# Request order of weights and cache pieces, pieces of four sequences, and four staging tiles in an eight-core decoder-layer kernel

**Trace summary.** How to read it: one execution, slowest core, us unless ns; L and a number is a source line. 1 busy time by engine, 2 the same in 40 slices (tenths; PEclk the granted TensorE clock), 3 DMA queues, 4 the chain that set the end, 5 groups by cost and what they waited for, 6 DMA issues and landing times.

```text
span 2225.3 us, 33390 instructions; the slowest of 8 cores (2202.3 to 2225.3 us)
## 1 busy us (share of the span) xinstructions
PE 2096.6 (94%) x13034; PEld 1110.7 (50%) x13264; DVE 831.7 (37%) x1232; ACT 484.5 (22%) x963; POOL 164.7 (7%) x311
## 2 busy tenths in 40 slices
PE   4999999999999889899899999999999999999978
PEld 2444555555555456655444434444555555555433
DVE  3434677753222116242701423324042423333216
ACT  2332447650000005424501010011100000000013
POOL 0000000000000000101011111110000000100000
PEclk8999999999999999999999999999999999999989
DMA  9424148788557872999478987988477676777334
GB/s 231 152 80 76 29 82 187 170 192 189 105 100 133 174 133 41 168 174 154 83 128 156 162 152 138 166 151 152 73 134 126 105 138 110 123 124 126 53 86 170
DMA packets 61224, 290.72 MB, mean 131 GB/s; under 512 B 7184, under 2 KB 10768, under 8 KB 39440
## 3 DMA queue, kind: packets, MB, share of 16 engines
q0 software_dynamic: 44208, 226.54, 59.1%
q1 hardware_dynamic: 16864, 62.03, 8.4%
HBM read 494.48 MB, written 20.59 MB: 231 GB/s over the span
## 4 chain that ended last, share of the span: by engine, by line
PE 85%; DMA 6%; DVE 4%; issue 3%; ACT 2%; DVEq 0%; SPq 0%; ACTq 0%; POOL 0%; POOLq 0%
PE PS L379 41%; PE PS L1198 12%; PE PS L440 5%; PE PS L428 5%; PE PS L789 3%; PE PS L1165 2%; PE PS L913 2%; PE PS L882 2%; DMA RX<-xs 2%; DMA SL<-w_xqt 2%; PE PS L1023 1%; DMA RX<-xprev 1%; PE PS L850 1%; PE PS L707 1%; DMA mvo<-Sf 1%
## 5 line engine op out<-in xcount | busy, mean ns | idle before, releaser
L379 PE MATMUL PS<-RH,SL 128*128 128x512 bf16 (+2 forms) x4903 | 898.0, 339 | 22.9 <-DMA SL<-w_up 14.8
L379 PEld LDWEIGHTS PS<-RH,SL 128*128 128x128 bf16 x5008 | 438.0, 98 | 466.5 <-issue 30.7
L1198 PE MATMUL PS<-SL,RA 128*128 128x512 bf16 x1185 | 269.2, 383 | 9.5 <-DVE RX L2074 6.9
L2014 DVE TENSOR_TENSOR RA<-MKV,PS 128x512 bf16<-128x512 f32 (+1 forms) x112 | 61.4, 597 | 555.5 <-PE PS L379 546.1
L2074 DVE TENSOR_TENSOR RX<-RX,PS 128x512 f32<-128x512 f32 x340 | 231.9, 687 | 89.9 <-PE PS L1198 69.4
L1198 PEld LDWEIGHTS PS<-SL,RA 128*128 128x128 bf16 x1216 | 117.8, 99 | 150.9 <-issue 19.2
L1546 ACT ACTIVATE MKV<-PS 128x512 f32<-128x512 f32 (+1 forms) x112 | 51.9, 527 | 644.0 <-PE PS L379 630.6
L428 PE MATMUL PS<-RH,SL 128*128 128x512 bf16 (+2 forms) x790 | 136.3, 323 | 3.0 <-DVE RA L1772 0.8
L789 PE MATMUL PS<-SL,RA 128*128 128x512 bf16 x563 | 126.1, 383 | 5.9 <-DVE RX L1870 5.0
L428 PEld LDWEIGHTS PS<-RH,SL 128*128 128x128 bf16 x816 | 67.6, 97 | 62.9 <-issue 1.4
L789 PEld LDWEIGHTS PS<-SL,RA 128*128 128x128 bf16 x576 | 56.5, 99 | 72.7 <-issue 8.2
(11 more groups left out here) (219 smaller groups left out, 1852.4 us busy)
## 6 DMA issues: line engine op xcount, KB each, us to landing
SL<-w_in POOLq DMA_DIRECT2D x24, 1024.0 KB, 12.0
SL<-w_gate POOLq DMA_DIRECT2D x22, 1024.0 KB, 11.7
SL<-w_up POOLq DMA_DIRECT2D x22, 1024.0 KB, 13.3
SL<-w_down POOLq DMA_DIRECT2D x20, 1024.0 KB, 12.5
RA<-ck POOLq DMA_DIRECT2D x32, 512.0 KB, 9.7
RA<-cv POOLq DMA_DIRECT2D x32, 512.0 KB, 9.3
RX<-xp SPq DMA_DIRECT2D x13, 1024.0 KB, 7.7
RA<-w_gs POOLq DMA_DIRECT2D x20, 512.0 KB, 5.7
```

The source lines that it names most:

```text
L379: ins = pe.matmul(psf(k, b0 + i, n), w[:, kc, 128 * c:128 * c + 128], src[:, kc, t0:t0 + n], start=kc == 0, stop=kc == KC - 1)
L1198: ins = pe.matmul(psf(k, down_bank(n)), k.hid[:, g % 2, k_, 128 * t:128 * t + 128], w[:, k_, co:co + 512], start=k_ == 0, stop=k_ == 3)
L2014: dve.tensor_tensor(out=k.hid[:, g % 2, i % 4, t0:t0 + n], in0=k.gsb[:, t0:t0 + n], in1=psf(k, 3 + b, n), op=ALU.mult).then_inc(*S["v_hid" ...
```

**Timings so far.**

- time, median of 3 (lowest, highest): 2230.04 us (2228.75, 2323.38)
- the profiled execution: 2226.89 us, span 2225.3 us on the slowest core; the eight cores 2202.3 to 2225.3 us
- TensorE matmuls busy: 2096.6 us (94%)
- VectorE, ScalarE, GpSimd busy: 831.7, 484.5, 164.7 us
- granted TensorE clock, mean of this core: 0.983 of full speed
- chain that ended last: PE 85%, DMA 6%, DVE 4%, issue 3%, ACT 2%
- first 56 us: TensorE busy 27.8 us, DMA share 0.95, 232 GB/s
- 1000 to 1560 us (cross-attention, samples beside): TensorE busy 535.6 us, DMA share 0.83
- 2100 to 2225 us (last FFN group, final norm): TensorE busy 98.5 us, granted clock 0.91
- matmuls on cached keys, on cached values: 256 of 256 columns, 128 of 512 columns
- longest wait of TensorE for the first weight block: 4.6 us, at 16.5 to 21.1 us

**Task.**

```python
# x: prompt and sample tokens, D = 2048
z = rmsnorm(x) @ w_in                      # q k v g | bg cg hin
x = x + concat(silu(g) * groupnorm(retention(q, k, v, state)),
               bg * conv3(cg * hin)) @ w_out
mk, mv = rmsnorm(mem) @ w_mk, rmsnorm(mem) @ w_mv        # prompt only, both are outputs too
q = rmsnorm(x) @ w_xq                      # 4 heads of 512
p = softmax(q @ mk.T * 512**-0.5)          # 256 memory tokens
x = x + (p @ mv) @ w_xo                    # samples: mk, mv are cache_mem_k, cache_mem_v (inputs)
x = x + (silu(rmsnorm(x) @ w_gate) * (rmsnorm(x) @ w_up)) @ w_down    # 5632 hidden
y = rmsnorm(x)
```

**Patch.** The plan of the sample units becomes a string of counts for each step; the sort of the two request streams goes by the step in which the buffer comes free, then by stream, and the requests for the two last `w_down` blocks are an entry of that order instead of standing behind the last piece. At the start the second weight block waits for the third tile of x, and the first `w_mv` blocks wait for the first residual tiles. A cache piece holds four sequences and half of the depth (keys) or half of the memory tokens (values), with the host layout to match. Staging goes from two tiles to four. One softmax turn moves by one unit.

```diff
+SIDE_COUNTS = (
+    "0000000211000000210100000001120100002110000010111100010010111021322113"
+    "22113121131030114013131031212201140131312000000000"
+)
 def side_plan():
 ...
-    gap = {("q", 3): 1.5, ("k", 7): 4.5, ("t", 0): 1.5, ("v", 7): 1.5, ("o", 0): 1.5, ("x", 3): 3.0}
-    length = {"wk": 1.8, "s": 3.6, "vw": 1.8, "pv": 3.6}
-    plan, now, credit, ready, at = {}, 0.0, -0.5, 0.0, 0
-    for step in range(ffn_step(LAGG, 0)):
-        took, rate = (length[XA_STEPS[step][0]], 0.135) if step < NXA else (7.0, 0.195)
...
+    plan, at = {}, 0
+    for step, n in enumerate(SIDE_COUNTS):
+        if n != "0":
+            plan[step] = units[at:at + int(n)]
+            at += int(n)
...
-    k.mst = k.Sf[:, 4:8, :].rearrange("p (a x) e -> p a (x e)", a=2)
+    k.mst = k.Sf[:, :, :].rearrange("p (a x) e -> p a (x e)", a=4)
...
 def pe_side_keys(k, pe, hd, b, n):
-    j, g0 = b // 2, 2 * (b % 2)
-    kt = k.ring[:, n % 4, :].rearrange("p (i c n) -> p i c n", i=2, c=4)
+    j = b // 2
+    kt = k.ring[:, n % 4, :].rearrange("p (i c n) -> p i c n", i=4, c=2)
...
-    for dc in range(4):
-        for i in range(2):
-            p0 = 32 * (g0 + i)
+    for c in range(2):
+        dc = 2 * (b % 2) + c
+        for i in range(4):
+            p0 = 32 * i
             ins = pe.matmul(k.PS[p0:p0 + 32, side_bank("k", b), 256 * (j % 2):256 * (j % 2) + 256], k.qs[:, dc, p0:p0 + 32],
-                            kt[:, i, dc, :], start=dc == 0, stop=dc == 3)
+                            kt[:, i, c, :], start=dc == 0, stop=dc == 3)
...
 def pe_side_values(k, pe, hd, b, n):
-    j, g0 = b // 2, 2 * (b % 2)
-    vt = k.ring[:, n % 4, :].rearrange("p (i c e) -> p i c e", i=2, c=2)
+    j, nt = b // 2, b % 2
+    vt = k.ring[:, n % 4, :].rearrange("p (i e) -> p i e", i=4)
...
-    for nt in range(2):
-        for i in range(2):
-            p0 = 32 * (g0 + i)
-            ins = pe.matmul(k.PS[p0:p0 + 32, SB, :], k.psT[:, j, nt, p0:p0 + 32], vt[:, i, nt, :], start=j == 0 and nt == 0, stop=j == 3 and nt == 1)
+    for i in range(4):
+        p0 = 32 * i
+        ins = pe.matmul(k.PS[p0:p0 + 32, SB, :], k.psT[:, j, nt, p0:p0 + 32], vt[:, i, :], start=b == 0, stop=b == 7)
...
 # pe_xa, act_xa, in the branch of "vw"
-            if i == 0:
+            if i == 1:
                 pe_attn_turn(k, pe, 4 * h + 3, held)
...
 # act_mem_values; act_mem_keys alike, SyncE's stores use mst[b % 4]
-            act.wait_ge(*S["d_mst%d" % (b % 2)].at(6 + b))
-        act.activation(out=k.mst[:, b % 2, 128 * c:128 * c + 128], in_=psf(k, 4 + c, 128), func=AF.Copy)
+            act.wait_ge(*S["d_mst%d" % (b % 4)].at(4 + b))
+        act.activation(out=k.mst[:, b % 4, 128 * c:128 * c + 128], in_=psf(k, 4 + c, 128), func=AF.Copy)
...
 # pool_program
-    weights(0, 2)
+    weights(0, 1)
+    pool.wait_ge(*S["d_x2"].at(2))
+    weights(1, 2)
     pool.wait_ge(*S["d_x3"].at(3))
...
     pool.wait_ge(*S["p_proj"].at("bg", 3, 1))
+    pool.wait_ge(*S["d_xb0"].total())
     values(0)
     values(1)
...
-    later = [(k.step.get(("main", j - NSLOT), -1), k.step.get(("main", j), len(XA_STEPS) + 12 * NG), 0, j) for j in range(k.wxo[0][0], len(k.W.blocks))]
-    later += [(k.step["piece", n - 4] if n >= 4 else -1, k.step["piece", n], 1, n) for n in range(len(PIECES))]
-    for _, _, side, n in sorted(later):
-        if side:
+    later = [(k.step.get(("main", j - NSLOT), -1), 0, j) for j in range(k.wxo[0][0], len(k.W.blocks))]
+    later += [(k.step["piece", n - 4] if n >= 4 else -1, 1, n) for n in range(len(PIECES))]
+    later.append((k.step["piece", len(PIECES) - 1], 2, 0))
+    for _, side, n in sorted(later):
+        if side == 0:
+            weights(n, n + 1)
+        elif side == 1:
             piece(n)
         else:
-            weights(n, n + 1)
-        if side and n == len(PIECES) - 1:
-            sig, event = k.used["piece", n]
+            sig, event = k.used["piece", len(PIECES) - 1]
             pool.wait_ge(*S[sig].at(*event))
             for i in range(2):
                 pool.dma_start(out=k.dlast[i].rearrange("p a b -> p (a b)"), in_=k.w_down[2 * (NG - 1) + i]).then_inc(*S["d_v%d" % i].tick("down"))
```

More of the change, by code:

```diff
@@ L64, in side_plan @@
     units += [("n", 3, 0), ("n", 3, 1)]
-    gap = {("q", 3): 1.5, ("k", 7): 4.5, ("t", 0): 1.5, ("v", 7): 1.5, ("o", 0): 1.5, ("x", 3): 3.0}
-    length = {"wk": 1.8, "s": 3.6, "vw": 1.8, "pv": 3.6}
-    plan, now, credit, ready, at = {}, 0.0, -0.5, 0.0, 0
-    for step in range(ffn_step(LAGG, 0)):
-        took, rate = (length[XA_STEPS[step][0]], 0.135) if step < NXA else (7.0, 0.195)
[L70 to L83, removed]
+    plan, at = {}, 0
[3 more added lines that the diff above has]
+            at += int(n)
+    assert at == len(units) and len(SIDE_COUNTS) == ffn_step(LAGG, 0)
     for sg in range(LAGG):
@@ L128 @@
 SIGS_DMA = (
-    "d_norm d_idb d_cst d_mask d_rot d_rotp d_mem d_srp d_sr0 d_sr1 d_sr2 d_so0 d_so1 d_so2 d_mst0 d_mst1 d_sc d_scp d_scs "
+    "d_norm d_idb d_cst d_mask d_rot d_rotp d_mem d_srp d_sr0 d_sr1 d_sr2 d_so0 d_so1 d_so2 d_mst0 d_mst1 d_mst2 d_mst3 d_sc d_scp d_scs "
     "d_sb0 d_sb1 d_x0 d_x1 d_x2 d_x3 d_w0 d_w1 d_w2 d_w3 d_c0 d_c1 d_c2 d_c3 d_m4 d_g d_y0 d_y1 "
@@ L1390, in act_mem_keys @@
             act.wait_ge(*S["d_srp"].total())
-        if c == 0 and b >= 2:
-            act.wait_ge(*S["d_mst%d" % (b % 2)].at(b - 2))
-        act.activation(out=k.mst[:, b % 2, 128 * c:128 * c + 128], in_=psf(k, 6 + c, 128), func=AF.Copy)
+        if c == 0 and b >= 4:
+            act.wait_ge(*S["d_mst%d" % (b % 4)].at(b - 4))
+        act.activation(out=k.mst[:, b % 4, 128 * c:128 * c + 128], in_=psf(k, 6 + c, 128), func=AF.Copy)
         act.activation(out=k.mkT[:, 2 * b + c, :], in_=psf(k, 6 + c, 256), func=AF.Copy).then_inc(*S["a_mm"].tick("k", b, c))
@@ L1487, in act_side @@
             if a == 0:
-                for name in ("d_mst0", "d_mst1"):
+                for name in ("d_mst0", "d_mst1", "d_mst2", "d_mst3"):
                     act.wait_ge(*S[name].total())
@@ L2231, in keys_out @@
         sp.wait_ge(*S["a_mm"].at("k", b, 1))
-        sp.dma_start(out=k.mko[:, 2 * b:2 * b + 2, :], in_=k.mst[:, b % 2, :].rearrange("p (c l) -> p c l", c=2)).then_inc(*S["d_mst%d" % (b % 2)].tick(b))
+        sp.dma_start(out=k.mko[:, 2 * b:2 * b + 2, :], in_=k.mst[:, b % 4, :].rearrange("p (c l) -> p c l", c=2)).then_inc(*S["d_mst%d" % (b % 4)].tick(b))
     for b in range(7):
@@ L2246, in sp_program @@
         sp.wait_ge(*S["a_mm"].at("v", b, 1))
-        sp.dma_start(out=k.mvo[:, 2 * b:2 * b + 2, :], in_=k.mst[:, b % 2, :].rearrange("p (c l) -> p c l", c=2)).then_inc(*S["d_mst%d" % (b % 2)].tick(8 + b))
+        sp.dma_start(out=k.mvo[:, 2 * b:2 * b + 2, :], in_=k.mst[:, b % 4, :].rearrange("p (c l) -> p c l", c=2)).then_inc(*S["d_mst%d" % (b % 4)].tick(8 + b))
     sp.wait_ge(*S["p_proj"].at("up", 4 * NG - 1))
@@ L2255, in sp_program @@
         sp.dma_start(out=k.ys[:, 512 * cb:512 * cb + 512], in_=k.yst[:, (NT - 1) % 2, 512 * cb:512 * cb + 512]).then_inc(*S["d_y0"].tick(NT - 1, cb))
-    for name in ("d_y0", "d_y1", "d_srp", "d_so0", "d_so1", "d_so2", "d_mst0", "d_mst1", "d_scp", "d_scs"):
+    for name in ("d_y0", "d_y1", "d_srp", "d_so0", "d_so1", "d_so2", "d_mst0", "d_mst1", "d_mst2", "d_mst3", "d_scp", "d_scs"):
         sp.wait_ge(*S[name].total())
@@ L2330, in _core_inputs @@
     m["sconv"] = np.ascontiguousarray(sconv.transpose(2, 1, 0))
[L2331 to L2335, removed]
+    ck = cache_mem_k[0, NSEQ * c:NSEQ * (c + 1)].reshape(4, 4, NMEM, 4, 2, 2, 128)
+    m["ck"] = np.ascontiguousarray(ck.transpose(3, 1, 4, 6, 0, 5, 2)).reshape(4, 8, 128, 2048)
+    cv = cache_mem_v[0, NSEQ * c:NSEQ * (c + 1)].reshape(4, 4, 2, 128, 4, 512)
+    m["cv"] = np.ascontiguousarray(cv.transpose(4, 1, 2, 3, 0, 5)).reshape(4, 8, 128, 2048)
     m.update(_consts(half))
```

**After the run.** The kernel now needs 2.8% less time.

| | before | after |
|---|---|---|
| time, median of 5 | 2228.75 us | 2166.16 us |
| ratio of times, 95% interval | | 0.9718 (0.9704 to 0.9732) |
| profiled execution, its span | 2226.89, 2225.3 us | 2165.72, 2164.2 us |
| spans of the eight cores | 2202.3 to 2225.3 us | 2154.3 to 2164.2 us |
| mean granted clock of the slowest core | 0.983 | 0.994 |

What follows compares the result with a forecast made beforehand. TensorE, its matmuls busy 94% of the span, was taken as the bound. Savings of 14.8 + 1.7 + 10 + 5 + 2 + 10 = 43.5 us gave 2186.5 us; 1.5 us for new waits made it 2188 us, range 2168 to 2212 us.

Steps and rivals of the forecast that it cites:

- The wait for the last w_up block, 14.8 us, goes whole: Longest DMA wait: w_up was requested just behind two w_down requests; asked some 35 us earlier, all 14.8 us go.
- The clock behind it, 1.7 us: Behind the w_up wait 16 matmuls took 5.38 us instead of 3.7 us; 1.7 us more return.
- 10 us for staging and 5 us for residual tiles, at their length alone: Two more staging tiles save 10 of 10.9 us behind memory-value copies; holding w_mv saves 5 us behind a residual add.
- The pieces of four sequences, 10 us: Matmuls on cached keys and values: four column groups instead of two save 10 of 14.5 us.
- The halving: Four 32-column groups would at best halve matmul cost again: values 128 x 55 ns, keys 256 x 29 ns.
- The new plan costs 1.5 us: The new plan could create waits for pieces in cross-attention, where DMA is 83% busy; 1.5 us taken off the gain.
- The start, 2 us: Reordering the requests at the start, where DMA is 95% busy, saves 2 us.
- Five or more stalls for late pieces, each of some 10 us with a slow clock behind it: Bunched units make pieces land late repeatedly; the kernel ends slower, near 2245 us; slower by over 2% had chance 0.05.

Runs made afterwards that it cites:

- these three fixes alone: Kernel before with the w_down requests as an entry of the order, four staging tiles, and w_mv held for the residual tiles: 2188.09 us, ratio 0.9822.

**Why the prediction was wrong.**

The main cause of the measured 62.6 us: three waits of TensorE were removed, together with the time at the lower clock behind them. With these three fixes alone the kernel went from 2228.03 to 2188.09 us, 39.9 us, for 29.8 us of waits. The new plan of the sample units brought 10.7 us on top (2188.09 to 2177.38 us). The last 11.2 us, to 2166.16 us, are by difference those of the new start, the moved softmax turn, the pieces of four and the tie rule together. Of these, 7.6 us lie ahead of the mixer output on the slowest cores (696.7 and 689.1 us) and 6.1 us in the mean of eight cores, where only the new start differs. The moved softmax turn was not run by itself.

The prediction said 2188 us, range 2168 to 2212 us; the direction was right, the gain of 42 us too small, and the time lies just below the range. Step by step:

- *The wait for the last w_up block, 14.8 us, goes whole.* Right in size: with the whole old sort of the requests put back into the changed kernel a wait of 15.6 us returns. The reason given, that the request stood behind the w_down requests, was half of it. With those requests put back alone the time stayed at 2164.6 us, since the new tie rule (of two requests whose buffers come free in the same step, the main weight block goes first) asks for w_up ahead of the last sample piece; either part suffices.
- *The clock behind it, 1.7 us.* Right kind, 2.3 us measured (144 matmuls in 26.12 instead of 23.80 us).
- *10 us for staging and 5 us for residual tiles, at their length alone.* This failed first: the clock term was given to one wait and not to the others. The mixer-output stage, which held both, got 20.9 us shorter for 15.0 us of waits. Its granted clock went from 0.95 to 1.00, and with the three waits removed alone its matmuls took 157.97 instead of 164.00 us. With two staging tiles put back it got 19.4 us longer for 13.7 us of waits. The three waits together were put at 31.5 us and are worth 39.9.
- *The pieces of four sequences, 10 us.* Far too high, which hid part of the terms that were too low. With pieces of two the time is 2167.85 us, not measurably different from 2166.16 us. The matmuls on cached keys and values fell from 31.2 to 21.5 us with the whole change, nearly as much as the sum had, but 4.5 us of that came with the plan; the pieces alone took off 5.2 us, and the waits for pieces grew by 1.6 us. The halving was taken as nearly full: a value matmul of 512 columns cost 118 ns before (15.1/128), 102 ns with pieces of two under the new plan (13.0/128) and 81 ns with pieces of four (10.4/128). Against full-width matmuls at 240 ns each (898.0 us by 3744), that is 2.0 and 2.4 times the rate with two column groups (sequences side by side, each on 32 of the array's 128 columns) and 3.0 times with four. "TensorE: Matmul & The Clock Gate" of the Trainium skill, in "Why this matters for your kernels", has 2.38 times for three such tiles; no run here has three, and two tiles came as high here under the new plan.
- *The new plan costs 1.5 us.* This failed in sign, and by the largest amount: with the plan added to the three fixes the kernel gained 10.7 us. The sum held no term for 6.9 us of waits behind residual adds in the FFN and 3.7 us ahead of a sample query, which stood in the list of waits. A softmax of the sample stream sat in the vector queue before the adds that free the banks; the new plan places it elsewhere and moves 6 of its 106 units forward into cross-attention. With it the two waits are gone from the trace and the FFN stage is 19.5 us shorter, while cross-attention, with a new wait of 3.9 us, is 5.7 us longer. How the FFN's gain divides between the waits, the clock behind them and the moved units was not measured.
- *The start, 2 us.* Low. Up to the mixer output the slowest cores differ by 5.5 us, the means of eight cores by 4.4 us (692.4 and 688.0). In all eight kernels traced with the new start this mean is 687.9 to 689.1 us; in the three with the old start it is 692.4, 695.2 and 694.1 us. ScalarE's first pass over the third tile of x begins at 22.37 us instead of 28.39, and the second weight block is now requested at 22.77 us, behind that tile. That this is the cause was read from the traces; no run has the new start alone.
- *Five or more stalls for late pieces, each of some 10 us with a slow clock behind it,* did not come in that size: there were five such waits, 6.2 us in all, the longest 2.8 us.

How much of the surplus of 10.1 us (39.9 less 29.8) is the clock has a bound from the traces: the slowest core had 74.1 us at the lower level before and 50.0 us with the three waits removed, and at half speed the matmuls lost at most half of the 24.1 us between, 12 us. With the old sort put back and the w_up wait filled with 12.25 us of extra matmuls the run was not shorter (2184.4 against 2182.5 us). On the slowest core 4.0 us of idleness remained and the clock fell again; so the clock's price is shown on groups of matmuls, not on the whole time.

**What to carry to other kernels.**

On a kernel bound by TensorE, price each wait at its length plus the slow matmuls behind it, for every wait of some us and not for the longest alone: here three waits of 29.8 us were worth 39.9 us. Go through the whole list of waits, the small ones on the vector engine too, and ask of each whether the change moves what stands in front of it. When two request streams share one queue, look at the ties of the order: what is asked for at the same release decides whether a long wait of one stream holds the other.

**What was not expected of the hardware.**

- Nearly the same idleness had two outcomes: 4.01 us on one core went with 6.8 us at the lower clock and 144 matmuls in 26.27 us, 3.90 us on another with none and 23.80 us. On a third core the clock fell after only 3.27 us, so in this run the length of the idleness alone did not decide it.
- In the profiled execution of the changed kernel, TensorE was 96 or 97% busy on each of the eight cores, and each had a mean granted clock of 0.994 or 0.995.
- Under the same plan, matmuls of 32 columns' width on four column groups cost 81 ns for 512 columns against 102 ns on two, far from the halving. The plan moved this figure too: under the old plan they cost 93 ns on four groups (11.9/128) and 118 ns on two.
